# RWKV-7 rounds: a fourth and an eighth power replaced by three products with the fourth power's transpose

## The edit

The fourth power D4 is no longer made; its transpose D4t is. T8 is now reached by H1 = T2 + D4 T2, H2 = T2 + D4 H1, T8 = T2 + D4 H2 (T2 here is the sum after the second step), each a product with D4t and one VectorE sum. D8t, its copies, and D4's copies go. On TensorE the a rate's product goes ahead of D2, and k's products (AK, RK) behind D2t. The identity sums (T1) move from VectorE's `dve_head` to the end of its round; k's masks go behind the decay scans; GpSimd waits for k's products.

```diff
--- before.py
+++ after.py
@@ -2483,8 +2483,7 @@
 
                 s = {n_: flat(n_).rearrange("p (h t) -> p h t", t=L) for n_ in names}
                 s["W"] = (scratch[:] if x == 0 else arena[:, 0:512]).rearrange("p (h t) -> p h t", t=L)
-                s.update(D4=s["D"], D4t=s["Dt"], D8t=s["D2t"], N=s["D"], V1=s["D2"], V2=s["D2t"], V3=s["Dt"], U=s["D2t"])
-                s["T D2"] = beside("D2", "T")
+                s.update(D4t=s["Dt"], H1=s["D2"], H2=s["D2t"], N=s["D"], V1=s["D2"], V2=s["D2t"], V3=s["Dt"], U=s["D2t"])
                 s["a0 r0"], s["a1 r1"] = beside("a0", "r0"), beside("a1", "r1")
                 ends = arena[:, 34304 + 16 * x:34320 + 16 * x]
                 s["end0"], s["end1"] = ends[:, 0:8], ends[:, 8:16]
@@ -2666,12 +2665,10 @@
                     for d in range(2):
                         pe.wait_ge(*at_last(("S", d)))
                     both("W1 Xt", ("a", "S b"), parts=("W1", "Xt"))
-                    if seg == 1:
-                        take_pair("AK RK", "AK", "RK")
-                        both("AK RK", ("k", "a r"), parts=("AK", "RK"))
-                    else:
-                        take("AK")
-                        both("AK", ("k", "a"))
+                if front:
+                    take("za")
+                    low_rank("za", b_a2, b_al)
+                if main:
                     take("D2")
                     for g in range(2):
                         ready(g, "D", "Dt")
@@ -2679,16 +2676,20 @@
                     take("D2t")
                     for g in range(2):
                         each("D2t", [("D", "Dt")], g)
-                if front:
-                    take("za")
-                    low_rank("za", b_a2, b_al)
                 if main:
-                    take_pair("D4 T2", "D4", "T2")
+                    if seg == 1:
+                        take_pair("AK RK", "AK", "RK")
+                        both("AK RK", ("k", "a r"), parts=("AK", "RK"))
+                    else:
+                        take("AK")
+                        both("AK", ("k", "a"))
+                    take("T2")
                     for g in range(2):
-                        ready(g, "T1", "D2", "D2t")
-                        each("D4 T2", [("D2t", "T D2")], g, parts=("D4", "T2"))
+                        ready(g, "T1", "D2t")
+                        each("T2", [("D2t", "T")], g)
                     take("D4t")
                     for g in range(2):
+                        ready(g, "D2")
                         each("D4t", [("D2", "D2t")], g)
                     take("W")
                     for g in range(2):
@@ -2697,22 +2698,22 @@
                     for g in range(2):
                         ready(g, "AK")
                         each("W", [("AK", "vt")], g)
-                    take("T4")
+                    take("H1")
                     for g in range(2):
                         ready(g, "T2", "D4t")
-                        each("T4", [("D4t", "T")], g)
-                    take("D8t")
+                        each("H1", [("D4t", "T")], g)
+                    take("H2")
                     for g in range(2):
-                        ready(g, "D4")
-                        each("D8t", [("D4", "D4t")], g)
+                        ready(g, "H1")
+                        each("H2", [("D4t", "H1")], g)
                 if seg == 1:
                     take("Y1")
                     both("Y1", ("S", "r"))
                 if main:
                     take("T8")
                     for g in range(2):
-                        ready(g, "T4", "D8t")
-                        each("T8", [("D8t", "T")], g)
+                        ready(g, "H2")
+                        each("T8", [("D4t", "H2")], g)
                     take("N")
                     for g in range(2):
                         ready(g, "T8", "Ot")
@@ -2802,15 +2803,12 @@
                         squashed("za", d, "next_b", 1)
                 if main:
                     for g in range(2):
-                        act.wait_ge(*at_(("T2 read", g)))
-                        copied("D4", g)
-                    for g in range(2):
                         copied("D4t", g)
                 if front:
                     for d in range(2):
                         decays(d)
                 if main:
-                    for n_ in ("D8t", "N", "V1"):
+                    for n_ in ("N", "V1"):
                         for g in range(2):
                             copied(n_, g)
                 if front and following["front"]:
@@ -2832,6 +2830,8 @@
                 if seg == 1:
                     for g in range(2):
                         masked("RB", "RB", g, 1, "RB read")
+
+            def dve_sum():
                 for g in range(2):
                     go(vadd(now[g]["T"], now[g]["D"], stackid[:].unsqueeze(1).to_broadcast([P, 8, L])), g, "T1")
 
@@ -2872,22 +2872,25 @@
                             dve.wait_ge(*at_(("W1 read", g)))
                         masked("Dt", "Xt", g, 4)
                         masked("Ot", "Xt", g, 5, "Xt read")
+                if front:
+                    for d in range(2):
+                        scan_decay(d)
+                if main:
                     for g in range(2):
                         masked("AK", "AK", g, 0, "AK read")
                         if seg == 1:
                             masked("RK", "RK", g, 1, "RK read")
-                if front:
-                    for d in range(2):
-                        scan_decay(d)
-                if main:
                     for g in range(2):
                         add_power("T2", g)
                     for g in range(2):
                         dve.wait_ge(*at_(("W1", g)))
                         dve.wait_ge(*at_(("W product", g)))
                         go(vadd(now[g]["W"], now[g]["W"], view(g, "W")), g, "W", "W read")
-                    for g in range(2):
-                        add_power("T4", g)
+                    for n_ in ("H1", "H2"):
+                        for g in range(2):
+                            s = now[g]
+                            dve.wait_ge(*at_((n_ + " product", g)))
+                            go(vadd(s[n_], s["T"], view(g, n_)), g, n_, n_ + " read")
                 if front:
                     for d in range(2):
                         s = now[d]
@@ -2931,6 +2934,8 @@
                         go(vmul(s["S"], s["S"], end), d, "S")
                 if seg == 1:
                     onto_output("Y")
+                if front:
+                    following["dve sum"]()
 
             def pool_round():
                 def go(ins, d, label):
@@ -2940,6 +2945,8 @@
                     return x.unsqueeze(2).to_broadcast([P, 8, L])
 
                 g = nc.gpsimd.tensor_tensor
+                for x in range(2):
+                    pool.wait_ge(*at_(("AK product", x)))
                 for d in range(2):
                     s = now[d]
                     pool.wait_ge(*at_(("tanh za", d)))
@@ -2954,7 +2961,7 @@
                     go(g(t, t, chunk(b_k, next_seg, j, d), ALU.mult), d, "t k")
 
             return {"front": front, "pe": pe_round, "act": act_round, "dve": dve_round, "pool": pool_round, "pe decay": pe_decay,
-                    "act decay": act_decay, "pe head": pe_head, "dve head": dve_head}
+                    "act decay": act_decay, "pe head": pe_head, "dve head": dve_head, "dve sum": dve_sum}
 
         def rwkv_chunks():
             chunks = [(seg, j) for seg in range(2) for j in range(NC_ // L)]
```

## The computation

```python
def rwkv7_scan(r, w, k, v, a, b, state):
    def step(S, inp):
        r_t, w_t, k_t, v_t, a_t, b_t = inp
        sa = jnp.einsum('bhvk,bhk->bhv', S, a_t)
        S = S * w_t[:, :, None, :] + sa[..., None] * b_t[:, :, None, :] + v_t[..., None] * k_t[:, :, None, :]
        return S, jnp.einsum('bhvk,bhk->bhv', S, r_t)
    state, ys = lax.scan(step, state, tuple(jnp.moveaxis(t, 1, 0) for t in (r, w, k, v, a, b)))
    return jnp.moveaxis(ys, 0, 1), state
```

## The kernel as it stood

| what | value |
|---|---|
| median of 3 runs | 2301.28 us (2298.77 to 2306.51) |
| the profiled execution | 2312.86 us, its span 2310.8 us |
| granted TensorE clock, whole span | 0.917 |
| RWKV rounds, 1478 to 1830 us | 352 us; PE busy 321.72, DVE 235.92, ACT 162.18, POOL 70.39; granted clock 1.00 |

### One profiled run, no edit

How to read it: one execution, slowest core, us unless ns; L and a number is a source line. 1 busy time by engine, 2 the same in 40 slices (tenths; PEclk the granted TensorE clock), 3 DMA queues, 4 the chain that set the end, 5 groups by cost and what they waited for, 6 DMA issues and landing times. The chain is left out here.

```text
span 2310.8 us, 54088 instructions
## 1 busy us (share of the span) xinstructions
PE 1985.9 (86%) x23877; PEld 1376.1 (60%) x23877; DVE 923.6 (40%) x1660; ACT 687.9 (30%) x1509; POOL 323.1 (14%) x210
## 2 busy tenths in 40 slices
PE   6999998997979888998578798799998897977775
PEld 3777765445854444555344587788988755634443
DVE  3193235586041111111235478466767443111102
ACT  3234534574230000100133343644543312000001
POOL 1433310001401000000100245221221000000000
PEclk8999999799979998999888999799999977988888
DMA  8554533203354798678820131000000125899975
GB/s 297 188 207 146 183 145 134 86 0 110 109 217 187 255 348 323 242 267 316 303 86 27 37 104 34 3 4 4 4 4 4 58 65 217 303 385 358 359 292 182
DMA packets 133312, 380.86 MB, mean 165 GB/s; under 512 B 14394, under 2 KB 43670, under 8 KB 115926
## 3 DMA queue, kind: packets, MB, share of 16 engines
q1 hardware_dynamic: 114528, 343.82, 40.4%
q10 hardware_dynamic: 15094, 20.99, 3.0%
q0 software_dynamic: 3456, 12.58, 1.5%
HBM read 634.54 MB, written 25.95 MB: 286 GB/s over the span
## 5 line engine op out<-in xcount | busy, mean ns | idle before, releaser
L371 PE MATMUL banks<-parts 128*128 128x512 f32 (+1 forms) x1096 | 244.0, 374 | 14.6 <-POOL parts L1523 7.6
L1814 PE MATMUL banks<-arena 128*32 128x256 f32 x1696 | 218.8, 403 | 38.1 <-DMA arena<-in_exp_w_up_dram 38.1
L371 PEld LDWEIGHTS banks<-parts 128*128 128x128 f32 x1096 | 194.1, 191 | 55.0 <-POOL parts L2388 9.5
L1815 PE MATMUL banks<-arena 128*32 128x256 f32 x1696 | 218.7, 403 | 0.0
L1880 ACT ACTIVATE arena<-banks 64x256 f32<-64x256 f32 x78 | 29.7, 380 | 556.9 <-PE banks L1815 371.1
L1814 PEld LDWEIGHTS banks<-arena 128*32 128x32 f32 x1696 | 102.1, 116 | 119.1 <-DMA arena<-in_exp_w_up_dram 42.1
L371 PE MATMUL banks<-arena,ring 128*128 128x256 f32 (+2 forms) x560 | 163.9, 460 | 9.4 <-PEq L318 8.5
L379 DVE TENSOR_TENSOR arena<-banks,arena 64x256 f32<-64x256 f32 (+3 forms) x136 | 71.0, 522 | 230.5 <-ACT arena L1880 145.1
L2005 DVE COPY arena<-banks 128x256 f32<-128x256 f32 x78 | 33.1, 425 | 323.3 <-DMA y_sorted<-arena 244.0
L1836 PE MATMUL banks<-arena 128*32 128x256 f32 x1696 | 117.5, 424 | 43.2 <-DVE arena L1995 24.6
L371 PEld LDWEIGHTS banks<-arena,ring 128*128 128x128 f32 (+1 forms) x560 | 108.7, 199 | 60.9 <-issue 47.6
(11 more groups left out here) (371 smaller groups left out, 3712.6 us busy)
## 6 DMA issues: line engine op xcount, KB each, us to landing
arena<-in_exp_w_gate_dram SPq DMA_DIRECT2D x106, 1024.0 KB
arena<-in_exp_w_up_dram SPq DMA_DIRECT2D x106, 1024.0 KB
arena<-in_exp_w_down_dram SPq DMA_DIRECT2D x53, 2048.0 KB
ring<-in_exp_w_gate_dram SPq DMA_DIRECT2D x50, 1024.0 KB
ring<-in_exp_w_up_dram SPq DMA_DIRECT2D x50, 1024.0 KB
ring<-in_exp_w_down_dram SPq DMA_DIRECT2D x25, 2048.0 KB
ring<-in_w_mod_dram SPq DMA_DIRECT2D x24, 2048.0 KB, 9.0
ring<-in_ab_w_in_dram SPq DMA_DIRECT2D x10, 2048.0 KB, 13.7
```

The costliest lines, as they stand in the source:

```text
L371: m = nc.tensor.matmul(o, a, b, start=first and n == 0, stop=last and n == len(pairs) - 1)
L1814: nc.tensor.matmul(o[r:r + BLOCK, 0:256], x, up[:, k, c], start=k == 0, stop=k == KD - 1)
L1815: m = nc.tensor.matmul(o[64 + r:64 + r + BLOCK, 0:256], x, gate[:, k, c], start=k == 0, stop=k == KD - 1)
```

## Expected

The prediction took TensorE, busy 91% of the eight RWKV rounds, as the bound. N's later starts (+20 us), earlier state sums (-4) and the last round (-3) made +13 us, so 2314 us, range 2300 to 2323.

## Measured

Change in run time: +1.0%.

The changed kernel takes 2328.1 us (median of 5 runs, 2326.71 to 2332.29) where the kernel before takes 2303.75 us (median of 5, 2298.77 to 2311.45). The ratio is 1.0104, 95% interval 1.0083 to 1.0125: 24 us slower, 19 to 29 by the interval. The profiled execution of after took 2327.46 us, its span 2325.4 us.

What follows compares the result with a forecast made beforehand.

Steps and rivals of the forecast that it cites:

- T2, or k's pair, has to wait for the bank of the a rate's product.: TensorE in RWKV rounds: bank held through tanh; T2 ends about 0.6 us later in the latent half, 1.8 us in context.
- The front operations come ahead of T8's sum, and N waits 2.2 to 2.6 us.: VectorE in RWKV rounds: four front operations (3.0 us) precede T8's sum; N's wait grows from 0.4 to 0.7 us.
- The sum's product of 64 columns in place of 128 (fourth power and sum) saves 1.75 us a round.: TensorE in RWKV rounds: 3.65 us for both groups becomes 1.9 us, saving 14 us over eight rounds.
- The stall ahead of the second powers closes.: TensorE in RWKV rounds: moving k's products saves about 1.5 us a round in the latent half, nothing in context.
- The state sums, earlier, give 4 us.: RWKV rounds: late identity sums let the state sums start some 0.7 us earlier, counted as -4 us.
- The sum is +13 us: N starts later by 20, less 4 and 3.: RWKV rounds: N 3.4 us later in four context rounds, 2.1 in three latent; state sums -4, last round -3.
- About 10 us faster, if tanh frees its bank in time and the front operations fit into gaps.: RWKV rounds, opposite case: saved TensorE columns and closed stall remain, giving 2291 us; chance of faster 0.1.

## Review

### Why the time came out on the forecast side, and at nearly twice the forecast size

The main cause: in the changed kernel TensorE idles in two places of each of seven RWKV rounds where it hardly idled before, 37 us more in all, and behind ten of these fourteen waits it then works for 3 us or more at half clock, which costs another 15.6 us. With the rotation of banks skipping the one that ScalarE still reads, the kernel took 2302.1 us and not 2328.1; with VectorE's T8 sums ahead of its front operations 2316.0; with both 2285.2, below the 2303.4 of the kernel before on the same chip. The forecast was 2314 us, 13 above the kernel before, with a range up to 2323; measured were 2328.1, 24 above.

Over seven rounds (between the first and the eighth copy of W1 into `scratch`, all in us; medians are of the whole program):

| kernel | seven rounds | TensorE busy | not busy | granted clock | median |
|---|---|---|---|---|---|
| before | 320.0 | 291.9 | 28.1 | 0.99 | 2303.4 |
| after | 351.5 | 294.7 | 56.8 | 0.95 | 2328.1 |
| after, bank of the rate's product skipped | 318.9 | 282.1 | 36.8 | 0.99 | 2302.1 |
| after, T8's sums ahead of the front operations | 335.7 | 288.3 | 47.4 | 0.96 | 2316.0 |
| after, both | 305.8 | 279.1 | 26.7 | 0.99 | 2285.2 |
| after, the waits filled with idle products | 332.8 | 311.3 | 21.5 | 1.00 | 2312.8 |

The growth of 31.5 us splits so: -12.7 for fewer columns (busy time of before less that with both edits), +15.6 for the lower clock (busy time of after less that with both edits, at the same products), +28.7 not busy.

Point by point:

- **"T2, or k's pair, has to wait for the bank of the a rate's product."** Right. The product is now taken four banks ahead of them, and ScalarE frees its bank only after tanh of 3.37 us. TensorE waited 3.1 us in each of four context rounds and 4.1 us in each of three latent ones, 24.7 us in all; before, never. With only the choice of bank changed these waits went, and 26 us with them.
- **"The front operations come ahead of T8's sum, and N waits 2.2 to 2.6 us."** Right: 2.48 us in a context round, 2.20 in a latent one; 16.5 us in seven rounds where it was 4.0. With the sums put first, 3.2 us of it were left. But that edit gave only 15.8 us in the rounds, because a later wait for a VectorE sum grew from 2.7 to 7.1 us.
- **"The sum's product of 64 columns in place of 128 (fourth power and sum) saves 1.75 us a round."** Right: TensorE was busy 12.7 us less in seven rounds (forecast 12.3), seen in the kernel with both waits gone. In the changed kernel it is hidden by the clock.
- **"The stall ahead of the second powers closes."** Right: the waits of the 64x64 products for VectorE's masks went from 4.2 us to 1.0.
- **"The state sums, earlier, give 4 us."** Near: TensorE's waits for VectorE where a round opens went from 9.2 us to 3.7, 5.5 less. With the two long waits (24.7 and 12.5 us more) and the closed stall (3.2 less) this makes 28.5 of the 28.7 us that TensorE was idle longer.
- **"The sum is +13 us: N starts later by 20, less 4 and 3."** This step failed. For seven rounds the forecast was +16 (20 less 4). Measured were +31.5, and without the 15.6 us of the lower clock +15.9. (The rest of the program took 1.4 us less, where 3 were forecast for the last round.) The sum priced every wait by its own length and every product at 0.93 us a group, as if the clock stayed where it was before (0.99 over the seven rounds). The missing term is the clock. In the third round T2's groups took 1.73 and 1.60 us, at a granted clock of 0.51, and those behind N up to 1.7, at 0.50. The first round shows the sum without that term: there both waits stand and the clock stayed at 1.00, N started 3.0 us later after the copy of W1 than before (forecast 3.4), and the round grew by 2.9 us (45.5 for 42.6); the other six grew by 3.7 to 6.1. Products that nobody reads, put into the waits, show that the term hangs on idleness: clock 1.00, T2's groups 0.95 us, and 15 us off the whole in spite of more work.
- **"About 10 us faster, if tanh frees its bank in time and the front operations fit into gaps."** That way was real as a mechanism, though in this kernel the front operations had to be put behind T8's sum and not into gaps: with both waits gone, the kernel was 18 us faster than before. The 10 us were too few by the forecast's own terms: 14 us of saved columns and some 4.5 of closed stall (1.5 in three latent rounds) make 18.5.

The Trainium skill ("TensorE: Matmul & The Clock Gate", section "HAM oscillation — how this bites in real kernels") describes a kernel whose TensorE waits in every pass of a loop and therefore starts each pass at the lower clock, so that the cost of the transition is paid once a pass. This trace agrees behind ten of fourteen waits, as in the third round with 0.51 and 0.50 behind its two waits; behind the other four, both of the first round among them, the clock stayed up. The same page, section "Terms", puts the penalty at the throttled time times one less the ratio. An estimate by it: a mean granted clock of 0.95 with a ratio of one half means a tenth of 351.5 us throttled, and half of that, 17.6 us, lost against a clock of 1.00. The busy times gave 15.6 against a kernel whose clock was 0.99, and the idle products, with the clock at 1.00, took 18.7 us off the rounds.

What stays open: the profiles put the stage 30 us longer (31.5 in seven rounds, less 1.4 from there to the end), the medians of the whole program 24 us, interval 19 to 29. The kernel before was profiled in an execution 9 us over its median, and the rest of that difference was not followed up. How the lower clock divides between the two waits can be read from TensorE's busy time, 279.1 us with both gone: the bank waits alone added 9.2 us (288.3), the waits ahead of N alone 2.9 (282.1), both together 15.6. Why the clock fell behind some of these waits and not behind others of the same length is open.

### What to carry to other kernels

When a product is moved ahead in a stage whose PSUM banks go round, count to the next user of its bank and ask when its reader, on an engine that works strictly in order, will get to it: the product moved here, its reader did not. Lay out the slowest helper engine's list as well, since a sum that is one product later pushes everything behind it past the next consumer. And price a new wait of TensorE by what the clock does behind it: here 31.5 us were 28.7 of idleness and 15.6 of clock, less 12.7 saved.

### What the runs showed of the hardware

- Waits of TensorE of 3.1 to 4.1 us for a bank and of 2.2 to 2.5 us for a sum, in rounds where it was busy 295 of 351.5 us, were followed by a granted clock at the lower level in ten cases of fourteen, for some 3 us mostly (0.51 in 1566.10 to 1569.30, 0.50 in 1583.00 to 1586.00) and once for 7 (1661 to 1668). That cost 15.6 us in seven rounds.
- The length of a wait alone does not decide it. In the first round waits of 3.12 and 2.48 us left the clock at 1.00. With the bank waits gone, the waits of 2.2 to 2.5 us ahead of N were followed by the lower level twice in seven rounds (0.53 in 1489.80 to 1493.00) and the seven rounds' clock was 0.99; with N's wait shortened, the bank waits were followed by it six times in seven, and the clock was 0.96.
- Products that nobody reads, put into an unavoidable wait, can pay for themselves: 80 a round in seven rounds made the kernel 15.3 us faster. Removing the waits was worth 43.
